# MLP weights converted to bf16 in memory ahead of their load

## What was changed

Two scratch tensors in memory hold the MLP matrices as bf16. In 16 transfers, two at a time, GpSimd's queue copies the pieces of `w1` and then of `w2` into them with conversion: a pair before head 0, one inside head 0, and one at the end of each of heads 0 to 5. The MLP's loads into SBUF keep their place and order and read the bf16 copies, behind a wait for all conversions of their matrix.

```diff
+CONV1 = (0, 1, 4, 5, 6, 7, 2, 3)
...
+    w1b_d = nc.dram_tensor("w1b_scr", [8, 128, 4, 8, 128], BF16, kind="Internal").ap()
+    w2b_d = nc.dram_tensor("w2b_scr", [8, 128, 32, 128], BF16, kind="Internal").ap()
...
+    d_w1b, d_w2b = d_wma[0], d_wma[1]
...
+        def convert(n):
+            for i in range(2 * n, 2 * n + 2):
+                if i < 8:
+                    e.dma_start(out=w1b_d[CONV1[i]], in_=w1_d[CONV1[i]]).then_inc(d_w1b, 16)
+                else:
+                    e.dma_start(out=w2b_d[W2L[i - 8]], in_=w2_d[W2L[i - 8]]).then_inc(d_w2b, 16)
...
         load_x(2)
+        convert(0)
         for h in range(8):
...
             if h < 7:
                 load_gates(h + 1)
+            if h == 0:
+                convert(1)
...
             if MODS[h][2] and mods_before(h + 1, 0) < 16:
                 load_mod(mods_before(h + 1, 0))
+            if h < 6:
+                convert(h + 2)
...
         def load_up(b):
             for i in range(2):
-                e.dma_start(out=w1[:, 8 * b + 4 * i:8 * b + 4 * i + 4, :, :], in_=w1_d[2 * b + i]).then_inc(d_w1[2 * b + i], 16)
+                e.dma_start(out=w1[:, 8 * b + 4 * i:8 * b + 4 * i + 4, :, :], in_=w1b_d[2 * b + i]).then_inc(d_w1[2 * b + i], 16)
...
                 e.wait_ge(v_xn2, 16)
+                e.wait_ge(d_w1b, 144)
                 load_up(0)
...
+            if j == 0:
+                e.wait_ge(d_w2b, 144)
             if j == 7:
                 e.wait_ge(a_h2, 32)
             jj = W2L[j]
-            e.dma_start(out=w2[:, jj, :, :], in_=w2_d[jj]).then_inc(d_w2[jj], 16)
+            e.dma_start(out=w2[:, jj, :, :], in_=w2b_d[jj]).then_inc(d_w2[jj], 16)
```

## What the kernel has to compute

```python
h_lat = modulate(rms_norm(x, g_mix[i]), sh1, sc1)
ux_l, uy_l, uf_l, ug_l = split_in_cols(h_lat @ w_in[i])
...
h_cf, h_cb, y_lru_l = bidir_rglru(xc_c, xc_l, w_a[i], b_a[i], w_x[i], b_x[i], lam[i])
x = x + gt1 * branch_merge(y_lru_l, uy_l, uf_l, ug_l, w_lru_out[i], w_f_out[i], w_out[i])
x = x + gt2 * sq_relu_mlp(modulate(rms_norm(x, g_mlp[i]), sh2, sc2), w1[i], w2[i])
...
def sq_relu_mlp(h, w1, w2):
    return jnp.square(jax.nn.relu(h @ w1)) @ w2
```

## The kernel as it stood

| | kernel before |
|---|---|
| device time, median of 3 runs (lowest to highest) | 1056.93 us (1055.48 to 1063.85) |
| the profiled execution's own time | 1048.34 us |
| its span on the slowest core | 1046.8 us |
| TensorE busy | 955.2 us (91%) |
| VectorE busy | 643.6 us (61%) |
| ScalarE busy | 496.4 us (47%) |
| GpSimd's queue: bytes, share of 16 DMA engines' span | 77.60 MB, 39.4% |
| SyncE's queue: bytes, share of 16 DMA engines' span | 58.23 MB, 16.0% |
| HBM read, written | 153.64 MB, 28.31 MB |

### Profiler output for the unedited kernel

How to read it: one execution, slowest core, us unless ns; L and a number is a source line. 1 busy time by engine, 2 the same in 40 slices (tenths; PEclk the granted TensorE clock), 3 DMA queues, 4 the chain that set the end, 5 groups by cost and what they waited for, 6 DMA issues and landing times.

```text
span 1046.8 us, 15889 instructions; the slowest of 8 cores (1039.2 to 1046.8 us)
## 1 busy us (share of the span) xinstructions
PE 955.2 (91%) x5312; PEld 500.2 (48%) x5390; DVE 643.6 (61%) x911; ACT 496.4 (47%) x679; POOL 126.3 (12%) x202
## 2 busy tenths in 40 slices
PE   2488798999999989999999999999999999999995
PEld 0234343444444434344344444444468646864584
DVE  5578766578877887553657752236565545544566
ACT  3276364888988998913535454102320332033202
POOL 2001000111111100107070001000012001200010
PEclk9589899999999999999999999999999999999998
DMA  9983212476555623395343999985856352634152
GB/s 219 165 227 82 35 21 31 64 91 73 75 79 71 81 31 46 46 189 176 127 156 55 200 207 189 189 208 221 278 185 214 109 201 74 202 129 161 58 185 81
DMA packets 35920, 136.85 MB, mean 131 GB/s; under 512 B 3969, under 2 KB 9602, under 8 KB 28546
## 3 DMA queue, kind: packets, MB, share of 16 engines
q0 software_dynamic: 22752, 77.60, 39.4%
q1 hardware_dynamic: 13090, 58.23, 16.0%
HBM read 153.64 MB, written 28.31 MB: 174 GB/s over the span
## 4 chain that ended last, share of the span: by engine, by line
PE 75%; DVE 9%; DMA 7%; issue 6%; ACT 2%; POOL 0%; DVEq 0%; SPq 0%; ACTq 0%; POOLq 0%
PE bank L677 21%; PE bank L720 11%; PE bank L592 5%; PE bank L692 5%; PE bank L573 5%; PE bank L620 5%; PE bank L650 5%; PE bank L637 4%; DMA wf<-win 3%; PE bank L488 3%; PE bank L558 3%; DMA xb<-x 3%; PE bank L500 2%; PE bank L581 2%; DMA wmb_s<-wmb 1%
## 5 line engine op out<-in xcount | busy, mean ns | idle before, releaser
L677 PE MATMUL bank<-hT,w_s 128*128 128x512 bf16 x1002 | 220.8, 379 | 1.2
L677 PEld LDWEIGHTS bank<-hT,w_s 128*128 128x128 bf16 x1024 | 100.2, 98 | 121.7 <-issue 2.3
L1003 ACT ACTIVATE hid<-bank 128x512 bf16<-128x512 f32 x128 | 76.3, 597 | 131.2 <-PE bank L677 131.1
L1371 DVE TENSOR_TENSOR hid<-hid 128x512 bf16<-128x512 bf16 x128 | 52.2, 424 | 102.3 <-ACT hid L1003 102.3
L720 PE MATMUL bank<-hid,part 128*128 128x256 bf16 x768 | 86.3, 273 | 0.4
L720 PEld LDWEIGHTS bank<-hid,part 128*128 128x128 bf16 x768 | 74.7, 98 | 11.2 <-issue 1.9
L1803 POOL DMA_DIRECT2D part<-wsum_scr x60 | 31.8, 530 | 340.0 <-PE bank L720 214.9
L573 PE MATMUL bank<-hT,wg_s 128*128 128x512 bf16 x249 | 60.8, 387 | 5.3 <-ACT g2b L953 3.9
L620 PE MATMUL bank<-hT,wg_s 128*128 128x512 bf16 x250 | 57.8, 387 | 4.2 <-ACT g L969 3.9
L650 PE MATMUL bank<-mg,wout_s 128*128 128x512 bf16 x251 | 56.3, 379 | 3.3 <-DVE xp L1346 1.7
L488 PE MATMUL bank<-hT,wx 128*128 128x512 bf16 x250 | 57.4, 379 | 0.3
(11 more groups left out here) (185 smaller groups left out, 1529.5 us busy)
## 6 DMA issues: line engine op xcount, KB each, us to landing
part<-wsum_scr POOLq DMA_DIRECT2D x60, 512.0 KB, 5.3
w_s<-w POOLq DMA_DIRECT2D x16, 1024.0 KB, 32.2
wsum_scr<-wsum SPq DMA_DIRECT2D x20, 512.0 KB, 4.4
xb<-x SPq DMA_DIRECT2D x8, 1024.0 KB, 12.5
wmb_s<-wmb POOLq DMA_DIRECT2D x16, 512.0 KB, 7.7
xp<-x SPq DMA_DIRECT2D x8, 1024.0 KB, 10.5
x_scr<-xp SPq DMA_DIRECT2D x8, 1024.0 KB, 9.6
wma<-wma POOLq DMA_DIRECT2D x4, 1024.0 KB, 21.7
```

The costliest lines, as they stand in the source:

```text
L677: ins = e.matmul(banks[W1B[i % 4]][:], lhsT=w1[:, ff, k, :], rhs=hT[:, b, k, :], start=k == 0, stop=k == 7)
L1003: e.activation(out=hid[:, ff, :], in_=banks[W1B[i % 4]][:], func=AF.Relu).then_inc(a_1, 1)
```

## Expected

It took TensorE to bound the kernel where the MLP weights load. Five head stalls of 5 us (25 us), less 1 us in the MLP, gave 1057 + 24 = 1081 us, range 1054 to 1120 us.

## Measured

The kernel now needs 4.0% more time.

The changed kernel takes 1103.35 us (median of 5 runs, 1097.66 to 1187.06), the kernel before 1056.93 us (with two more runs than the 3 of its table, still 1055.48 to 1063.85). The ratio is 1.0395 with a 95% interval of 1.0357 to 1.0433: slower by about 42 us by the ratio. In the executions of 1187.06 and 1109.77 us the cores of one die showed a lower granted clock than those of the other (0.87 to 0.89 against 0.95, and 0.94 to 0.96 against 0.96 to 0.97), and neither is in the ratio.

The account below looks back on a forecast made before the run.

Parts of the forecast that it names:

- the forecast of 24 us: Whole kernel: 25 us of stalls in the heads less 1 us gained in the MLP, added to 1057 us.
- At most 3.7 us to gain in the MLP, I count 1: MLP weight loading, 560 to 700 us: faster loads return at most TensorE's 3.7 us idle; 1 us counted.
- A pair costs 16 us, so the next `wmb` is in 28 us behind the pair, up to 6.5 us late: Heads: pair issued about 294 us, then 16 + 4 + 8; `wmb` in at 322 us, read at 315.5 us.
- 4 + 8: Heads, behind a pair: `wy` taken at 4 us, then the next `wmb` at 8 us to landing.
- Up to 6.5 us, I take 5, in each of heads 1 to 5: Heads 1 to 5: TensorE stands still up to 6.5 us for the late `wmb`; 5 us taken.
- transfer latencies overlap: Heads 1 to 5: reason given for taking a stall of 5 us rather than 6.5 us.
- 5 x 5 = 25 us: Heads 1 to 5: five TensorE stalls of 5 us each, 25 us in sum.
- a pair passes in 10 us: Rival, heads: contiguous pair takes 10 us or less, small loads in time, MLP gives 1 to 3 us: 1054 us; faster by over 1%: 0.07.
- a write to memory at half the rate: Rival, heads: each of five pairs costs 16 us more; about 1140 us at worst, called less likely, no separate chance.
- a head has about 15 us of free DMA time: Heads: DMA engines 0.59 busy from 250 to 320 us, so a 36.35 us head has room for about one pair.

## Review

### Why the prediction was right, and what it left out

The direction and the mechanism were right, and 1103 us lies inside the range of 1054 to 1120 us; the forecast of 24 us was too small against about 42 us measured. The main cause of the loss is that TensorE stalls for the adaLN tile `wmb` in the middle of the heads, because each of these small loads is queued behind two conversions of 2 MB read and 1 MB written each; the stalls are 28.6 us a core in the mean (19.9 to 36.3), for 1.2 us before. With 12 of the same 16 conversions issued one at a time the kernel took 1063.66 us instead of 1103.35 (1.1% over the kernel before, for 4.0%), and the stalls fell to 4.9 us.

- "At most 3.7 us to gain in the MLP, I count 1": right that little was to be had, and it was nothing. TensorE needed 441.5 us from the first MLP product to the end before and 442.3 us after, though the DMA engines' share in the two stretches with the MLP's loads fell from 0.90 and 0.95 to 0.55 and 0.47. With the conversions and the old fp32 loads the same stage took 441.6 us.
- "A pair costs 16 us, so the next `wmb` is in 28 us behind the pair, up to 6.5 us late": close as a sum, by luck in its terms. In head 2 of core 7, the slowest, it was 31 us. The pair did not start at once, as it stood 6 us behind two small loads issued just ahead of it, and then ran for 19.6 us; but `wy` and `wmb` were in 5.5 us behind it, where the sum had 4 + 8. Over the heads that core's pairs ran for 12.7 to 20.5 us.
- "Up to 6.5 us, I take 5, in each of heads 1 to 5": right in the total, 28.6 us in the mean for 25, and wrong in the shape. On core 7 TensorE stood still 10.05, 9.17, 6.03 and 3.93 us in the middle of heads 1 to 4, and in head 5 only 2.13 us, at the third `wmb`. That "transfer latencies overlap" rested on no row; the trace bears it out for the two small loads and not for the pair.
- "5 x 5 = 25 us": here the largest term is missing. The sum priced a stall at its length. Behind the stall of 9.17 us TensorE ran at a granted clock of 0.83 over the next 15.4 us, 1.00 before, and lost 2.4 us more there; over the heads it was 36.7 - 27.4 = 9.3 us a core. The kernel before with only that load issued late, and no conversion in it, showed the same: 34.6 us of stalls, 10.1 us beside them, 1097.71 us in all. The Trainium skill, "TensorE: Matmul & The Clock Gate", section "Part 1: The HAM clock gate", says that "the default state is throttled, and activity releases the throttle"; the trace agrees, with 1.00 ahead of the stall, 0.73 in it and 0.83 behind it.
- The sum also spoke of one core. The time is the slowest core's, and the stalls are not alike: the core with 19.9 us of them had a span of 1067.8 us, that with 36.3 us one of 1096.0 us. The slowest core's span grew by 49.3 us in the profiled executions, the mean by 41.3.
- The rivals: that a pair passes in 10 us and nothing is late did not happen. Nor did a write to memory at half the rate: the stalls would have been 16 us longer each, and the longest of any was 10.5 us. The 1140 us given for it are 1057 + 5 x 16 and leave out the 24 us; on top of the forecast it would have been 1161 us. Since the forecast of 24 us lacked the terms above, it is in part luck that 1103 us still lay under the upper bound of 1120.
- That a head has about 15 us of free DMA time, one pair's worth, was nearly right as a number, but it was not what decided: with single conversions the DMA engines are 0.92 to 0.96 busy, and a head without a stall takes 36.40 us, as before. Free DMA time sufficed; what lacked was slack of one load, 12.6 us from its issue to its use at 279.17 us in the kernel before:

```profile
266.58 0.53 POOL L1659 DMA_DIRECT2D wmb_s<-wmb  x1 [0.28 <-issue]
```

On the order in the queue the Trainium skill, "DMA: Bandwidth & Descriptors", section "Two DMAs through the same engine are not ordered", says that within one queue of one DMA engine descriptors start in order. The trace fits: `wmb`, issued 9 us behind the pair, came 22 us after its own issue, where the median of such loads was 7.7 us before, and its packets began when those of the pair ended.

Left open: beside the heads, the merge stage grew by 3.9 us in the mean (185.2 to 189.1), on some cores by up to 9 (core 7: 183.6 to 192.6) and on others not at all. Core 7 has a granted clock of 0.94 to 0.97 there, for 1.00 before:

```profile
461.00:501.00 40.00, 37.04 (x164) 15.91 (x163) 20.51 (x14) 28.40 (x30) 4.24 (x8) 0.96 0.55 94
501.00:530.00 29.00, 29.00 (x127) 12.70 (x127) 8.91 (x16) 4.18 (x7) 13.09 (x13) 0.94 0.68 205
```

A part of it needs no conversions: with only the small load issued late, three cores took 189.4 to 190.0 us for this stage, 183.6 to 186.6 before, at a granted clock of 0.98 to 0.99, 0.99 to 1.00 before. No run isolated what lowers the clock there.

### What to carry to other kernels

Bulk transfers moved into "free" DMA time must be cut small where they share an in-order queue with small loads on single buffers: compare the time of what may stand ahead with the slack from a small load's issue to its first reader, not the total with the free share. And before cheapening a load, look whether anyone waits for it: here TensorE waited for none of the MLP weights even at a DMA share of 0.95, so nothing could come back for what the conversions cost. In this kernel a TensorE stall of 4 to 10 us cost its length and 1.6 to 3 us more in the 13 us of products behind it.

### What the runs showed of the hardware

A stall of 2 to 10 us of TensorE, five times, costs its length and again about a third of it: 27.4 and 9.3 us in the changed kernel, 34.6 and 10.1 us with the late load alone. And 16 DMA engines can be 0.92 to 0.96 busy for a whole head, with conversions from memory to memory among the loads, and TensorE keeps its head time of 36.4 us at a granted clock of 1.00.
